# A two-block transformer on one core: the first block's mixer takes values first, then keys and queries head by head

## The chip, the cores and the metric
One Trainium2 chip, of which the kernel uses one core. The metric is the time of one execution on the device in microseconds (us). Engines are named PE (TensorE, matrix products), DVE (VectorE), ACT (ScalarE), POOL (GpSimd) and SP (SyncE, which issues loads).

## What is computed
`reference()` runs `first_block` and then `second_block` on 256 tokens of width 1024 (and, in the first block, 256 tokens of context). Each block has two layers. In every layer of the first block:

```python
lam = exp(sum(lam_q1 * lam_k1)) - exp(sum(lam_q2 * lam_k2)) + lam_init
h   = modulate(rms_norm(x, norm1_g[l]), mod[0], mod[1])   # mod: vectors from adaln(c, w_mod, b_mod)
ya  = chunk_gmlp(pa, P)                # gelu(u) * (w_s @ layer_norm(gelu(vg)) + b_s)
o   = blocked_diff_attn(q, k, v, lam)  # (softmax(q0 k0) - lam softmax(q1 k1)) v, 4 heads of 2 x 64
yb  = rms_norm(o, subln_g) * (1 - lam_init)
yc  = conformer_conv(pc, P)            # silu(layer_norm(dwconv31(a * sigmoid(g))))
x   = x + mod[2] * (concat([ya, yb, yc]) @ w_out[l])
x   = x + mod[5] * conv_ffn(modulate(rms_norm(x, norm2_g[l]), mod[3], mod[4]), P)
```

q and k are normalised per head and turned by an axial rotary embedding. In the first block's second layer (layer 1) the context gives only keys and values. The second block (layers 2 and 3) has a mixer of three kinds of attention and a SwiGLU. All products are in fp32.

## The kernel before
**Layout.** x stands feature-major in SBUF as 8 tiles of 128 features by 512 tokens (256 of x, 256 of context). An fp32 product is formed of three passes on rounded parts: high x high, high weights x low activations, low weights x high activations (L817, L818, L819; L844 for token-major products). A product of 128 output features over 8 tiles of inputs is thus 24 passes, and it is issued in two parts of 12.

**Weights.** They come in chunks of 2048 columns through a ring of four buffers (`load`, L1933, on SP's queue). Of each group of 1024 columns ACT makes the high part (`split`, L1047, row L1053) and DVE the low one (`split`, L1384, row L1389), two groups ahead.

**The order.** `Weave` (L225) writes one list of stages, and every engine walks this list from the front (`walk`, L748) and does what it has for each stage; semaphores do the rest. After each part of a product comes a "beat": each pending side task (a head's steps, the convolution's 31 taps, attention's steps, the modulation vectors) adds its next stage. A `drain` gives beats without products until no side task is left. So an engine never does a later stage before an earlier one, even when the earlier one waits.

**The first mixer** (`first_mixer`, L323). Products in this order: the convolution's gates and inputs, keys k0 to k3, queries q0 to q2 (layer 1: to q3), the four token groups of v, in layer 0 then q3, the two halves of u, and vg; then a drain and the output product. A head's steps are raw (ACT copies and squares the product), sum (PE), root (ACT's Sqrt, DVE's reciprocal), for k also norm, then rot and out; one step a beat. Attention is woven in from the third v product on: scores (PE, DVE maximum, ACT exponentials), mix (DVE), turn (PE transposes, ACT copies), values (PE, and a DVE copy at L1627). Each tap is two DVE instructions (L1505 for the first, L1509).

**Banks.** PSUM has four large and four small banks, each kind taken in turn (`Banks.take`, L559); who takes one waits until the taking four earlier has been drained. Products take large ones, a head's sum, scale and rot small ones.

**Modulation.** The shift, scale and gate vectors come from `mod` (L1406): DVE multiplies a 512 KB slab of w_modT with the activated conditions and sums, one instruction (L1413) per vector. POOL's queue brings the slabs into two buffers, modring (L1860). The first eight have buffers of their own. The eight vectors of the very first shift come from PE instead (`mods0`: L875, from w_mod).

**The start.** SP loads constants, x, context, the condition rows, w_mod, parameters and the ring; POOL's queue loads w_modT. ACT squares x tile by tile (L1064), PE sums the squares over features (L766, two passes for each matmul), then forms the first shift vectors (L875), DVE drains them (L1401), takes the reciprocal of the root (L1438), PE spreads it over the partitions (L773), and DVE and ACT write the normalised tiles (L1454, L1089, L1446).

**Norms.** Every norm ends with these last three rows, tile by tile, and the first product behind it takes each tile as it comes.

Of the kernel before, what the change touches and what calls it, by code (L numbers as in the profile page):

```python
# [96 lines left out]
def weights_plan():  # L97
# [27 lines left out]
    for layer in range(DEPTH):  # L125
# [3 lines left out]
        for c in range(2):  # L129
            pair(w, r(K0 + c * 2 * P, 2 * P), [("k", layer, 2 * c), ("k", layer, 2 * c + 1)])  # L130
        pair(w, r(Q0, 2 * P), [("q", layer, 0), ("q", layer, 1)])
        pair(w, r(Q0 + 2 * P, P), [("q", layer, 2)])
        if layer:
            pair(w, r(Q0 + 3 * P, P), [("q", layer, 3)])
        values(w, layer, "v", r(V0, H1 * V1))
        if layer == 0:
            pair(w, r(Q0 + 3 * P, P), [("q", layer, 3)])
# [86 lines left out]

class Weave:  # L225
# [15 lines left out]
    def product(self, key, then=()):  # L241
        for part in range(2):
            self.order.append(("product", GI[key], part))
            self.beat()
        if then:
            self.after.append(iter(then))

# [55 lines left out]
def attention(layer):  # L303

    items = diff_items(layer)
    last_of = {it: ("att_values", layer, it[2], it[3]) for it in items if it[4] == 1}
    squares = []
    for b, stages in enumerate(pipeline("att_scores", "att_mix", "att_turn", items, last_of)):
        out = []
        if b > 14 and squares:  # L310
            hd = squares.pop(0)
            out = [("sub_square", layer, hd), ("sub_sums", layer, hd)]
        squares += [s[2] for s in stages if s[0] == "att_values" and s[3] == (0 if layer else 1)]
        yield stages + out
# [4 lines left out]
def first_mixer(w, layer):  # L319
    gap = 1  # L320
    w.order.append(("norm", layer, 1))
    w.order.append(("lam", layer))
    for i in range(2):  # L323
        w.product(("conv_g", layer, i), [[("conv_gate", layer, i)]])
        w.product(("conv_a", layer, i), [[("conv_in", layer, i)]])

    def convolution():
# [4 lines left out]
        yield []  # L332
        for stage in ("conv_mean", "conv_centre", "conv_sums", "conv_root", "conv_norm"):
            yield [(stage, layer)]
            yield []
    w.beside.append(convolution())
    def heads(name, hds):
        names = ("qk_raw", "qk_sum", "qk_root") + ("qk_norm",) * (name == "k") + ("qk_rot", "qk_out")
        for hd in hds:
            w.product((name, layer, hd), apart(*((s, layer, name, hd) for s in names), idle=gap - 1))  # L340
    heads("k", range(H1))
    heads("q", range(H1 - 1 + layer))
    for c in range(4):
        if c == 2:
            w.beside.append(attention(layer))
        w.product(("v", layer, c), [[("v_out", layer)]] if c == 3 else ())
    heads("q", range(H1 - 1 + layer, H1))
    for i in range(2):
        w.product(("u", layer, i), [[("u_out", layer, i)]])
    for i in range(2):  # L350
        w.product(("vg", layer, i))
# [1774 lines left out]
```

## Time and profile before

| | before |
|---|---|
| median of 3 runs | 2216.83 us (2212.32 to 2217.84) |
| profiled execution | 2215.76 us, span 2214.4 us |
| PE busy | 1997.7 us, 90% |
| DVE busy | 1517.4 us, 69% |
| ACT busy | 903.8 us, 41% |
| POOL busy | 276.1 us, 12% |
| mean granted clock of PE | 0.944 |
| DMA | 354.29 MB, mean 160 GB/s |

How to read it: busy time is a sum over stages with different limits. The profile also lists the chain of work that ended last (which engine each stretch of the span waited for), groups of instructions by source line, and a timeline in which each instruction has its start, its duration and, in brackets, the idle time before it with the instruction that ended it. A granted clock of 1.0 is 2.4 GHz and 0.5 is 1.2 GHz.

### The profile page before, as it was taken

How to read it: one execution, taken by the hardware profiler on the slowest of the kernel's cores; microseconds unless marked ns; L12 is line 12 of the kernel's file. 1: busy time of each engine (PE TensorE's matmuls, PEld its weight loads, DVE VectorE, ACT ScalarE, POOL GpSimd, SP SyncE). 2: the span in 40 equal slices, each digit the busy share in tenths (PEclk: the TensorE clock that was granted, in tenths of full speed). 3: DMA queues.
4: the chain of work that ended last, by engine and by line, in shares of the span. 5: the costliest groups of instructions: out<-in, count | busy, mean ns of one | idle time of the engine just before them, and what ended most of it. 6: DMA issues, size and time to landing. Idle time of an engine off the chain costs nothing.

```text
span 2214.4 us, 30749 instructions
## 1 busy us (share of the span) xinstructions
PE 1997.7 (90%) x12376; PEld 1746.8 (79%) x12376; DVE 1517.4 (69%) x2742; ACT 903.8 (41%) x1513; POOL 276.1 (12%) x343
## 2 busy tenths in 40 slices
PE   4897658899899889877999899999999899999998
PEld 4775546587678768667999888878999788879998
DVE  4697678986677687789876557746546558646555
ACT  2332432333123234354554445634444445634443
POOL 1020000022122211001220110000220110001210
PEclk9999868799999989978999899999999899999999
DMA  8132113355766653335755333234455333244543
GB/s 332 67 133 102 50 57 122 126 190 178 263 239 221 233 194 127 130 106 214 284 202 198 140 144 115 96 143 161 178 183 196 122 135 132 87 151 153 190 168 137
DMA packets 70494, 354.29 MB, mean 160 GB/s; under 512 B 7504, under 2 KB 11984, under 8 KB 48080
## 3 DMA queue, kind: packets, MB, share of 16 engines
q1 hardware_dynamic: 43712, 255.32, 31.9%
q0 software_dynamic: 26640, 97.01, 12.2%
q8 instruction: 98, 1.61, 0.3%
q14 instruction: 44, 0.36, 0.0%
HBM read 351.24 MB, written 1.05 MB: 159 GB/s over the span
## 4 chain that ended last, share of the span: by engine, by line
PE 66%; DVE 21%; DMA 6%; ACT 3%; issue 2%; SPq 1%; POOL 0%; DVEq 0%; ACTq 0%
PE psum L817 17%; PE psum L818 16%; PE psum L819 16%; DVE sb_mod_scratch L1413 6%; DMA sb_modring<-w_modT 5%; PE psum L860 3%; PE psum L844 3%; DVE r_ring L1389 3%; PE psum L766 1%; DVE sb_tmp L1454 1%; PE psum L1013 1%; DVE sb_tmp L1509 1%; PE psum L875 1%; PE psum L1030 1%; DVE r_h_lo L1446 1%
## 5 line engine op out<-in xcount | busy, mean ns | idle before, releaser
L817 PE MATMUL psum<-r_h_hi,sb_hi 128*128 128x256 f32 (+1 forms) x2608 | 834.1, 320 | 49.0 <-DVE r_h_lo L1446 22.1
L819 PE MATMUL psum<-r_h_hi,r_ring 128*128 128x256 f32 (+1 forms) x2608 | 808.5, 310 | 0.0
L818 PE MATMUL psum<-r_h_lo,sb_hi 128*128 128x256 f32 (+1 forms) x2480 | 765.0, 308 | 0.0
L1053 ACT ACTIVATE sb_hi<-sb_ring 128x1024 fp32r<-128x1024 f32 (+3 forms) x490 | 478.2, 977 | 682.6 <-PE psum L819 625.8
L1389 DVE TENSOR_TENSOR r_ring<-sb_ring,sb_hi 128x1024 fp32r<-128x1024 f32 (+3 forms) x490 | 551.1, 1127 | 246.3 <-ACT sb_hi L1053 246.2
L817 PEld LDWEIGHTS psum<-r_h_hi,sb_hi 128*128 128x128 f32 x2608 | 502.3, 193 | 121.4 <-issue 52.2
L819 PEld LDWEIGHTS psum<-r_h_hi,r_ring 128*128 128x128 f32 x2608 | 502.9, 193 | 26.4
L818 PEld LDWEIGHTS psum<-r_h_lo,sb_hi 128*128 128x128 f32 x2480 | 479.6, 193 | 22.0
L1413 DVE SCALAR_TENSOR_TENSOR sb_mod_scratch<-sb_modring,sb_crow 128x1024 f32<-128x1024 f32 x224 | 290.7, 1298 | 81.5 <-DMA sb_modring<-w_modT 70.7
L817 PE MATMUL psum<-r_arena,sb_hi 128*128 128x256 f32 (+1 forms) x704 | 220.0, 313 | 14.3 <-DVE r_ring L1389 14.3
L818 PE MATMUL psum<-r_arena,sb_hi 128*128 128x256 f32 (+1 forms) x704 | 218.7, 311 | 0.0
L819 PE MATMUL psum<-r_arena,r_ring 128*128 128x256 f32 (+1 forms) x704 | 218.5, 310 | 0.0
L1866 POOL DMA_DIRECT2D sb_modring<-w_modT x176 | 96.7, 549 | 891.9 <-DVE sb_mod_scratch L1413 749.7
L1901 POOL TENSOR_TENSOR r_arena<-sb_tmp,r_arena 128x256 fp32r<-128x256 f32 (+1 forms) x88 | 119.9, 1362 | 611.3 <-ACT r_arena L1268 611.0
L817 PEld LDWEIGHTS psum<-r_arena,sb_hi 128*128 128x128 f32 x704 | 133.1, 189 | 26.9 <-DVE r_ring L1389 19.3
L819 PEld LDWEIGHTS psum<-r_arena,r_ring 128*128 128x128 f32 x704 | 133.2, 189 | 8.4
L818 PEld LDWEIGHTS psum<-r_arena,sb_hi 128*128 128x128 f32 x704 | 133.2, 189 | 7.7
L1689 DVE TENSOR_TENSOR sb_tmp<-sb_tmp,psum 128x256 f32<-128x256 f32 (+1 forms) x88 | 42.9, 487 | 51.3 <-PE psum L819 36.9
L1509 DVE SCALAR_TENSOR_TENSOR sb_tmp<-sb_arena,sb_params,sb_tmp 128x512 f32<-128x512 f32 (+1 forms) x120 | 76.4, 678 | 0.0
L844 PE MATMUL psum<-sb_hi,r_h_hi 128*128 128x512 f32 (+4 forms) x208 | 56.9, 375 | 19.8 <-ACT sb_arena L1149 10.0
L860 PE MATMUL psum<-sb_mix,sb_ring 128*128 128x256 f32 (+1 forms) x288 | 74.6, 401 | 0.0
L1089 ACT ACTIVATE r_h_hi<-sb_tmp,sb_mods 128x256 fp32r<-128x256 f32 x88 | 43.0, 506 | 68.0 <-DVE sb_tmp L1454 68.0
(246 smaller groups left out, 2056.6 us busy)
## 6 DMA issues: line engine op xcount, KB each, us to landing
sb_ring<-w_stream SPq DMA_DIRECT2D x174, 1024.0 KB, 4.8
sb_modring<-w_modT POOLq DMA_DIRECT2D x176, 512.0 KB, 4.4
sb_ring<-w_stream SPq DMA_DIRECT2D x64, 704.0 KB, 4.0
sb_arena<-w_mod SPq DMA_DIRECT2D x8, 512.0 KB, 12.8
sb_ring<-w_stream SPq DMA_DIRECT2D x4, 912.0 KB, 4.4
sb_ring<-w_stream SPq DMA_DIRECT2D x6, 512.0 KB, 3.6
sb_ring<-w_stream SPq DMA_DIRECT2D x4, 768.0 KB, 4.1
sb_ring<-w_stream SPq DMA_DIRECT2D x4, 640.0 KB, 3.8
```

The source lines that it names most:

```text
L817: mm(m.now[:, 0:n], hi[:, k, :], z_hi, start=begin, stop=False)
L818: mm(m.now[:, 0:n], hi[:, k, :], z_lo, start=False, stop=False)
L819: i = mm(m.now[:, 0:n], lo[:, k, :], z_hi, start=False, stop=end)
L844: i = mm(m.token_banks[tt][:, 0:ncol], z[:, tt * P:(tt + 1) * P], w[:, k, 0:ncol], start=begin, stop=end)
L860: i = mm(bank[:, 0:T], w[r0:r1, k, part * P:(part + 1) * P], m.mix[r0:r1, k, 0:T], start=n == 0, stop=n == 2)
L1053: act(m.high(grp), m.weights(grp)[0], ACT.Copy).then_inc(*highs.inc("hi", t))
L1089: act(m.h_hi_r[:, k, v * T:(v + 1) * T], m.half[10 + j % 4], ACT.Identity, bias=m.mod(layer, shift, k, v)).then_inc(*made.inc("h_high", la ...
L1389: tt(rounded, plain, m.high(grp).bitcast(F32), ALU.subtract).then_inc(*lows.inc("lo", t))
L1413: i = stt(m.mod_scratch[:], w[:, 0:D], 1.0, m.rows[min(vec, 1)][:], ALU.mult, ALU.mult, accum_out=m.mod(layer, which, k, vec % 2))
L1509: stt(y, a, m.p1("conv_w", 1, i * TAPS + d), y, ALU.mult, ALU.add).then_inc(*made.inc("tap", layer, d, i))
L1866: nc.gpsimd.dma_start(m.modring[n % 2][:], src).then_inc(*landed[n % 2].dma("mod_landed", n))
L1901: tt(lo, t, hi.bitcast(F32), ALU.subtract).then_inc(*made.inc("hid_low", layer, j))
```

## The change
1. **Start.** SP's order becomes constants, rows, two pairs of w_mod and w_modT slabs, x, context, five pairs, parameters, one weight chunk, the last pair, three chunks. The early w_modT slabs leave POOL's queue. PE forms the first shift vectors slab by slab as they land; POOL adds up the squares of x, so that PE sums one tile instead of eight, between the sixth and the seventh slab. The shift vectors are drained in two halves.
2. **The first mixer's order.** v comes first; then, head by head, k and q. Attention begins with head 2 and a wait of 1 beat (layer 0) or 7 beats (layer 1). v, u, vg and the second gate and input of the convolution are drained right behind their product (`now`). A head's sum, scale and rot take large banks. A value copy (now `att_kept`) comes a beat later than its product. The convolution's last steps stand in consecutive beats. The buffers of a head's raw, squares and cosines move. Three modulation vector pairs fewer stand in layer 0's drain, and one fewer ahead of tap 15; they come later.
3. **Two products behind a norm** (`pair`): the first gate and input of the convolution, and the first gate and value of each feed-forward stage, are formed tile by tile in turn, into two banks; the low split of the group after them is put off (`lows_plan`).

At the start, on SP (loads; `sb_crow` are the condition rows, `sb_arena`, `sb_mix` and `sb_h_lo` hold the early slabs, `sb_ring` the weights) and on PE (modulation from `w_mod` in `sb_arena`, sums with the ones of `sb_const`). SP before:

```order
L1939 DMA sb_const<-const 128x1371
L1940 DMA sb_x<-x 128x8x256
L1941 DMA sb_x<-ctx 128x8x256
L1943 DMA sb_crow<-rows 128x1024 x2
L1945 DMA sb_arena<-w_mod 128x1024 x8
L1952 DMA sb_params<-p 128x1711
L1936 DMA sb_ring<-w_stream 128x2048 x5
```

SP with the change:

```order
L2002 DMA sb_const<-const 128x1371
L2004 DMA sb_crow<-rows 128x1024 x2
L2012 DMA sb_arena<-w_mod 128x1024
L2014 DMA sb_arena<-w_modT 128x1024
...
L2007 DMA sb_x<-x 128x8x256
L2008 DMA sb_x<-ctx 128x8x256
...
L2020 DMA sb_params<-p 128x1711
L1999 DMA sb_ring<-w_stream 128x2048
...
L2014 DMA sb_h_lo<-w_modT 128x1024
L1999 DMA sb_ring<-w_stream 128x2048 x24
```

PE before, up to the first product's first tile:

```order
L766 MATMUL psum<-sb_const,sb_tmp 128x1 x32
L875 MATMUL psum<-sb_c_cols,sb_arena 128x2 x64
L773 MATMUL psum<-sb_const,sb_root_x 128x128 x4
L817 MATMUL psum<-r_h_hi,sb_hi 128x512
L818 MATMUL psum<-r_h_lo,sb_hi 128x512
```

PE with the change:

```order
L923 MATMUL psum<-sb_c_cols,sb_arena 128x2 x48
L796 MATMUL psum<-sb_const,sb_sqacc 128x1 x4
L923 MATMUL psum<-sb_c_cols,sb_arena 128x2 x16
L803 MATMUL psum<-sb_const,sb_root_x 128x128 x4
L864 MATMUL psum<-r_h_hi,sb_hi 128x512
```

The early w_modT slabs are now on SP's queue between the w_mod slabs, and the modulation stands ahead of the sums of x, which shrink from 32 matmuls to 4.

In layer 0's mixer under attention, on ACT (L1209, with the change L1263: a softmax's exponentials; L1219, L1273: copies of the turned probabilities; L1132, L1186: the root of a q head; L1137, L1191: of a k head; L1149: Gelu of u; L1053, L1101: a high split). Before, at the only root that stands there:

```order
L1219 ACTIVATE sb_arena<-psum 128x4x128
L1209 ACTIVATE sb_tmp,sb_cols<-psum,sb_cols,sb_q_scale 128x256 x2
L1053 ACTIVATE sb_hi<-sb_ring 128x1024
L1132 ACT_TABLE_LOAD
L1132 ACTIVATE sb_q_scale<-psum,sb_const 128x8
L1149 ACT_TABLE_LOAD
```

With the change, at the roots of q1 and k2:

```order
L1273 ACTIVATE sb_arena<-psum 128x2x128
L1263 ACTIVATE sb_tmp,sb_cols<-psum,sb_cols,sb_q_scale 128x512 x2
L1101 ACTIVATE sb_hi<-sb_ring 128x1024
L1186 ACT_TABLE_LOAD
L1186 ACTIVATE sb_q_scale<-psum,sb_const 128x8
L1175 ACTIVATE sb_mix<-psum 128x512
L1178 ACTIVATE sb_sqacc<-psum 128x512
...
L1263 ACT_TABLE_LOAD
...
L1191 ACT_TABLE_LOAD
L1191 ACTIVATE sb_root_k<-psum,sb_const 128x8
```

The roots of q1 to k3 and q3 now stand between exponentials, each with a table load before it and one after it, and the copy and square of the next head come behind the root; the whole program has 60 table loads on ACT instead of 47.

The diff, cut to its core:

```diff
@@ tables of products
-        for c in range(2):
-            pair(w, r(K0 + c * 2 * P, 2 * P), [("k", layer, 2 * c), ("k", layer, 2 * c + 1)])
...
         values(w, layer, "v", r(V0, H1 * V1))
+        for hd in range(H1):
+            pair(w, r(K0 + hd * P, P) + r(Q0 + hd * P, P), [("k", layer, hd), ("q", layer, hd)])
@@ Weave
-    def product(self, key, then=()):
+    def product(self, key, then=(), now=()):
         for part in range(2):
             self.order.append(("product", GI[key], part))
+            self.order += now if part else ()
             self.beat()
...
+    def pair(self, first, second, then, also):
+        for part in range(2):
+            self.order.append(("pair", GI[first], part))
+            self.beat()
+        self.after += [iter(then), iter(also)]
@@ attention
+    begin = 7 if layer else 1
+    yield from [[]] * begin
...
-        yield stages + out
+        yield kept + stages + out
+        kept = [("att_kept", *s[1:]) for s in stages if s[0] == "att_values"]
@@ first_mixer
+    w.pair(("conv_g", layer, 0), ("conv_a", layer, 0), [[("conv_gate", layer, 0)]], [[("conv_in", layer, 0)]])
+    w.product(("conv_g", layer, 1), now=[("conv_gate", layer, 1)])
+    w.product(("conv_a", layer, 1), now=[("conv_in", layer, 1)])
...
-    heads("k", range(H1))
-    heads("q", range(H1 - 1 + layer))
     for c in range(4):
-        if c == 2:
+        w.product(("v", layer, c), now=[("v_out", layer)] if c == 3 else ())
+    for hd in range(H1):
+        if hd == 2:
             w.beside.append(attention(layer))
-        w.product(("v", layer, c), [[("v_out", layer)]] if c == 3 else ())
-    heads("q", range(H1 - 1 + layer, H1))
+        for name, beats in (("k", (["raw"], ["sum"], ["root"], ["norm"], ["rot"], ["out"])),
+                            ("q", (["raw"], ["sum"], ["root", "rot"], ["out"]))):
+            w.product((name, layer, hd), [[("qk_" + s, layer, name, hd) for s in beat] for beat in beats])
     for i in range(2):
-        w.product(("u", layer, i), [[("u_out", layer, i)]])
+        w.product(("u", layer, i), now=[("u_out", layer, i)])
@@ feed-forward stages
+            if j == 0:
+                w.pair(("gate", layer, j), ("value", layer, j), gate, [[], []] + value)
+                continue
@@ PE: start
-            token_sums(bank, m.tmp[k % 4], 2 * T, ones[:, 0:1], k == 0, k == KT - 1).then_inc(*sums.inc("x_summed", k))
...
+            if k == KT - 2:
+                x_sums = bank_for("norm", 0, 1)
+                q.wait_ge(*at("x_squares"))
+                token_sums(x_sums, m.sqacc, 2 * T, ones[:, 0:1]).then_inc(*sums.inc("x_sums", 0, 1))
@@ PE: qk_sum (qk_norm and qk_rot alike)
-        bank = bank_for("qk_sum", layer, name, hd)
+        bank = bank_for("qk_sum", layer, name, hd, small=0)
@@ POOL: start
-        for n in range(EARLY_MODS + 2):
-            load(n)
+        for k in range(1, KT):
+            q.wait_ge(*at("x_square", k))
+            tt(m.sqacc[:], m.sqacc[:], m.tmp[k - 1][:], ALU.add).then_inc(*made.inc(*(["x_squares"] if k == KT - 1 else [])))
+            q.wait_ge(*made.now())
+        q.wait_ge(*at("mod_landed", EARLY_MODS - 1))
+        for n in range(2):
+            load(EARLY_MODS + n)
@@ SP: start
         for k in range(KT):
+            if k == 2:
+                dma(m.x[:, :, 0:T], a["x"]).then_inc(*inputs.dma())
+                dma(m.x[:, :, T:2 * T], a["ctx"]).then_inc(*inputs.dma("inputs"))
+            if k == KT - 1:
+                load_params(0)
+                load(0)
             dma(m.early[k], a["w_mod0"][k]).then_inc(*early[k].dma("early", k))
+            _, which, kt, _ = MODS[k]
+            dma(m.early[KT + k], a["w_modT"][which * KT + kt]).then_inc(*early_rows[k].dma("mod_landed", k))
```

## Rows read from the trace of the kernel before
**Rows 1.** The chain that ended last, share of the span by engine.

```profile
PE 66%; DVE 21%; DMA 6%; ACT 3%; issue 2%; SPq 1%; POOL 0%; DVEq 0%; ACTq 0%
```

**Rows 2.** DMA of 0 to 75 us: 40 slices' GB/s, total, issues with KB and median landing.

```profile
GB/s 26 281 328 380 403 402 395 401 395 395 405 380 401 418 419 413 409 409 412 436 426 419 419 424 419 170 13 0 0 0 0 0 0 0 0 0 0 0 0 4
DMA packets 5826, 18.38 MB, mean 245 GB/s; under 512 B 448, under 2 KB 2496, under 8 KB 5312
...
sb_ring<-w_stream SPq DMA_DIRECT2D x4, 1024.0 KB, 19.6
...
sb_modring<-w_modT POOLq DMA_DIRECT2D x2, 512.0 KB, 17.0
```

**Rows 3.** Timeline of the start: start us, us, engine, line, operation [idle before <- releaser].

```profile
30.66 13.79 PE L766 MATMUL psum<-sb_const,sb_tmp 128*128 128x1 f32 x64 [30.66 <-ACT sb_tmp L1064]
...
44.30 27.45 PE L875 MATMUL psum<-sb_c_cols,sb_arena 128*128 128x2 f32 x128
...
50.20 2.35 DVE L1389 TENSOR_TENSOR r_ring<-sb_ring,sb_hi 128x1024 fp32r<-128x1024 f32 x2
71.78 0.24 DVE L1401 TENSOR_TENSOR sb_mods<-psum,sb_const 128x8 f32<-128x8 f32 x2 [19.24 <-PE psum L875]
...
72.52 2.07 PE L773 MATMUL psum<-sb_const,sb_root_x 128*128 128x128 f32 x8 [0.77 <-DVE sb_root_x L1438]
74.63 1.26 DVE L1454 SCALAR_TENSOR_TENSOR sb_tmp<-sb_x,sb_acoef,psum 128x256 f32<-128x256 f32 x3 [2.17 <-PE psum L773]
```

**Rows 4.** Groups by line and shape, DVE, 88 to 360 us: count | busy, mean ns.

```profile
L1413 DVE SCALAR_TENSOR_TENSOR sb_mod_scratch<-sb_modring,sb_crow 128x1024 f32<-128x1024 f32 x55 | 67.4, 1225 | 3.7
...
L1567 DVE TENSOR_TENSOR sb_arena<-sb_arena,sb_tmp 128x256 f32<-128x256 f32 x7 | 3.0, 426 | 0.7
...
L1555 DVE SCALAR_TENSOR_TENSOR sb_tmp<-sb_tmp,sb_params,psum 128x256 f32<-128x256 f32 x4 | 1.9, 475 | 0.0
```

**Rows 5.** The same view for POOL over the whole span.

```profile
L1901 POOL TENSOR_TENSOR r_arena<-sb_tmp,r_arena 128x512 fp32r<-128x512 f32 x22 | 33.6, 1529 | 18.3 <-ACT r_arena L1268 18.1
```

**Rows 6.** Windows: us, busy (instructions) of PE, PEld, DVE, ACT, POOL; clock; DMA.

```profile
178.00:283.00 105.00, 74.93 (x352) 53.86 (x350) 77.92 (x163) 42.65 (x87) 5.09 (x9) 0.89 0.22 79
283.00:358.00 75.00, 41.77 (x179) 33.52 (x180) 49.40 (x115) 27.55 (x50) 3.76 (x7) 0.59 0.19 66
...
909.00:967.00 58.00, 47.26 (x234) 34.25 (x232) 45.41 (x99) 30.87 (x59) 1.77 (x4) 0.91 0.23 83
```

**Rows 7.** Timeline of DVE in layer 0's mixer: taps 15, 29, waits, first `out` split.

```profile
177.66 1.88 DVE L1509 SCALAR_TENSOR_TENSOR sb_tmp<-sb_arena,sb_params,sb_tmp 128x512 f32<-128x512 f32 x2
...
212.13 0.42 DVE L1627 COPY sb_mix<-psum 128x256 f32<-128x256 f32 x1 [7.92 <-PE psum L965]
...
238.29 0.20 DVE L1546 RECIPROCAL sb_q_scale<-sb_q_scale 128x8 f32<-128x8 f32 x1 [3.79 <-ACT sb_q_scale L1132]
...
265.10 0.42 DVE L1627 COPY sb_mix<-psum 128x256 f32<-128x256 f32 x1 [9.10 <-PE psum L965]
...
282.98 1.41 DVE L1509 SCALAR_TENSOR_TENSOR sb_tmp<-sb_arena,sb_params,sb_tmp 128x512 f32<-128x512 f32 x2
...
313.08 0.42 DVE L1627 COPY sb_mix<-psum 128x256 f32<-128x256 f32 x1 [9.50 <-PE psum L965]
...
358.53 1.23 DVE L1389 TENSOR_TENSOR r_ring<-sb_ring,sb_hi 128x1024 fp32r<-128x1024 f32 x1 [0.26 <-ACT sb_hi L1053]
```

**Rows 8.** Timeline of PE: bank waits in the mixers of layers 0 and 1.

```profile
205.69 0.76 PE L817 MATMUL psum<-r_h_hi,sb_hi 128*128 128x512 f32 x1 [8.28 <-ACT sb_arena L1143]
...
929.81 0.55 PE L817 MATMUL psum<-r_h_hi,sb_hi 128*128 128x256 f32 x1 [7.34 <-ACT sb_arena L1143]
```

**Rows 9.** Timeline of ACT at the root of q3, layer 0.

```profile
236.69 1.28 ACT L1132 ACT_TABLE_LOAD   x1
237.99 0.27 ACT L1132 ACTIVATE sb_q_scale<-psum,sb_const 128x8 f32<-128x8 f32 x1
```

**Rows 10.** Timeline of PE behind the second norm of layer 1.

```profile
1037.10 0.58 PE L817 MATMUL psum<-r_h_hi,sb_hi 128*128 128x256 f32 x1 [5.50 <-DVE r_ring L1389]
```

More of the change, by code:

```diff
@@ L222, with lows_plan @@
 SPLITS_AT = split_plan()
+def lows_plan():
+    out = [[[], list(now)] for now in SPLITS_AT]
+    for n, grp in enumerate(GROUPS):
+        if grp.key[0] in ("conv_a", "value") and grp.key[2] == 0:
+            out[n + 1][0] += out[n][1]
+            out[n][1] = []
+    return out
+LOWS_AT = lows_plan()
 class Weave:
@@ L821, in product, with pair @@
             i.then_inc(*products.inc("group", gi))
+    def pair(gi, part):
+        grps = GROUPS[gi:gi + 2]
+        if part == 0:
+            m.pair_banks = [bank_for(*grp.key, small=0) for grp in grps]
+        ks = parts_of(grps[0], part)
+        for k in ks:
+            for grp, bank in zip(grps, m.pair_banks):
+                q.wait_ge(*at("lo", grp.split))
+                _, lo = m.weights(grp)
+                hi, n = m.high(grp), width_of(grp)
+                z_hi, z_lo = activations(grp, grp.k0 + k)
+                mm(bank[:, 0:n], hi[:, k, :], z_hi, start=part == 0 and k == ks[0], stop=False)
+                mm(bank[:, 0:n], hi[:, k, :], z_lo, start=False, stop=False)
+                i = mm(bank[:, 0:n], lo[:, k, :], z_hi, start=False, stop=part == 1 and k == ks[-1])
+                if part == 1 and k == ks[-1]:
+                    i.then_inc(*products.inc("group", GI[grp.key]))
     def token_product(gi, part):
@@ L897, in qk_norm @@
     def qk_norm(layer, name, hd):
[L898 removed]
+        bank = bank_for("qk_scale", layer, hd, small=0)
         q.wait_ge(*at("k_wide", layer, hd))
@@ L1070, in product, with pair @@
         for t in SPLITS_AT[gi] if part == 0 else ():
+            split(t)
+    def pair(gi, part):
+        for t in SPLITS_AT[gi + part]:
             split(t)
@@ L1361, in branch_out @@
         act(m.h_hi_r[:, j, 0:T], m.half[3 * (j % 2)], ACT.Copy).then_inc(*made.inc("y_high", layer, j))
-    stages = dict(start=start, product=product, norm=norm, final=final, lam=lam, row=row, conv_gate=conv_gate, qk_raw=qk_raw,
+    stages = dict(start=start, product=product, pair=pair, norm=norm, final=final, lam=lam, row=row, conv_gate=conv_gate, qk_raw=qk_raw,
                   qk_root=qk_root, v_out=v_out, u_out=u_out, vg_out=vg_out, vg_norm=vg_norm, gmlp=gmlp,
@@ L1451, in norm @@
             seg = slice(vec * T, (vec + 1) * T)
+            if (layer, which, j) == (0, 1, 6):
+                mods0(1)
             if j >= 4:
@@ L1958, in product, with pair @@
             load(c + RING)
+    def pair(gi, part):
+        product(gi + 1, part)
     def load_next_params(layer):
@@ L1975, in final @@
         q.wait_ge(*at("stored"))
-    stages = dict(start=start, product=product, params=load_next_params, rel=load_rel, final=final)
+    stages = dict(start=start, product=product, pair=pair, params=load_next_params, rel=load_rel, final=final)
     walk(order, stages)
```

141 lines of the change are left out of this document (65 added, 76 removed).

## The prediction
> **What bounds the kernel now.** I first read the chain of waits: TensorE carries 66% of the span and VectorE 21% [rows 1], so a microsecond counts where one of these two is the last to finish, and the table of windows has to say which one that is, stage by stage. Four stretches matter.
>
> The first is the start. The DMA engines bring 18.38 MB in some 48 us and idle afterwards [rows 2], but the first normalised tile appears on VectorE only at 74.63 us [rows 3]. The timeline shows why: TensorE sums the squares of x from 30.66 us in 64 passes (13.79 us), and only then, from 44.30 us, forms the first modulation vectors in 128 passes (27.45 us); VectorE is done with everything else at 52.6 us and idles 19.24 us for them [rows 3].
>
> The second is layer 0's mixer under attention, 178 to 283 us: VectorE is busy 77.92 of 105 us, TensorE 74.93 [rows 6]. Neither is full: VectorE sits out waits of 7.92, 3.79 and 9.10 us [rows 7], and TensorE one of 8.28 us for a bank that ScalarE drains late [rows 8]. The third is the tail of that mixer, 283 to 358 us, with VectorE busy 49.40 of 75 us, TensorE 41.77 at a granted clock of 0.59 [rows 6]: a chain of short dependent steps. The fourth is layer 1's mixer, which has one bank wait of 7.34 us [rows 8].
>
> **The change, term by term.** The sum is made against the profiled execution, 2215.76 us.
>
> *Start.* On the queue the last early load (w_modT of k=7) now lies behind all of the start's 18.38 MB but three weight chunks of 1.05 MB and the two modring loads of 0.52 MB, that is behind 14.2 MB. Adding up the GB/s slices of 1.875 us, 14.2 MB have landed at 37.8 us [rows 2]. Behind it VectorE needs two vectors of 1.23 us [rows 4], the two low splits (2.35 us), 0.74 us from the drain of the vectors to the reciprocal and 2.11 us for TensorE's spread [rows 3]: 45.9, say 46.4 us instead of 74.63, **-28.2 us**. Nothing else is later by these rows: x and ctx land at about 16 us (5.95 MB into the order), GpSimd's seven adds of 1.53 us [rows 5] end near 30, TensorE's six modulation blocks before the x sums take 6 x 3.43 us (27.45/8) and end near 32, the eight passes 1.7 us, and the last block near 41; its half is wanted only at the seventh tile of the norm. Bounds: -30 us if the low splits fit in earlier; -22 us if GpSimd's adds take twice that row and the queue loses a tenth of its rate.
>
> *Layer 0, until tap 15.* All the same 13 products precede tap 15, but the head work of k1 to k3 and q1, q2 moves behind it, and one modulation vector pair (2.5 us) goes. A k head costs VectorE two steps of 0.475 and two of 0.43 (1.8 us), a q head 0.86 [rows 4]. VectorE could win 2.5 + 7.1 us; but its first root now waits until ten products are through instead of six, so I take **-4 us** (bounds -9.6 and -2.5).
>
> *Layer 0, tap 15 to tap 29.* Before: 177.66 to 282.98, 105.3 us for 14 beats [rows 7]. Taking out the three waits of 20.8 us leaves 84.5; the moved heads add 7.1: 91.6, or 6.5 us a beat. The old waits go because v and u are drained right behind their product. New ones come: five of these beats now hold the root of a head between softmax exponentials. What such a beat costs stands in the one that has it before: the exponentials of the beat before, a high split, a table load of 1.28 us, the root, and VectorE waits 3.79 us [rows 7, 9]. Five of them are 19 us. The next product on TensorE takes its large bank from the head whose copy and square stand behind that root on ScalarE, so TensorE starts later still. No row shows how much of that VectorE feels; it lies between nothing and 4.5 us a beat (the bank wait of 8.28 us [rows 8] less the 3.79), and I take 1.5 us, 7.5 us in all, near the lower end because VectorE needs that product two beats later. 91.6 + 19 + 7.5 = 118.1 against 105.3: **+13 us**. Bounds: -13.7 if all waits are covered; +31.8 if each of the five waits like the longest one, 9.10 us.
>
> The Trainium skill bears on this term ("ScalarE: Activation LUTs", "Table sets: the hidden batching unit"): it says to group activations that share a table set and not to alternate exp and sqrt, and its section "What ACT_TABLE_LOAD costs" prices a switch at 1283 ns of load plus some 1380 ns of drain. The rows agree on the load (1.28 us) but show no drain: the root begins 1.30 us after the load's start [rows 9]. With the skill's drain the 13 table loads that the changed program has more would cost 18 us more than I count.
>
> *Layer 0, the tail.* 75.5 us before [rows 7]. Three modulation pairs fewer stand in it (4 for 7): VectorE's 49.4 us become 41.8. Its idle 25.6 us lie in 14 drain beats; now there are 8, and the longest, a value copy waited for 9.50 us [rows 7], is deferred by a beat. Scaled by beats, 14.6 us are left: 56.4, **-19 us** (bounds -7.6, if only the vectors count, and -33, if no idle time is left).
>
> *Layer 1's mixer.* Attention starts at tap 21 instead of 18; three beats are 36 matmuls at 0.20 us (47.26 us for 234 [rows 6]), +7.3; the bank wait of 7.34 us [rows 8] goes. **0 us** (bounds -8, if the late start is covered by fewer drain beats; +12, if two roots cost 3.8 us each and two thirds of the bank wait stay).
>
> *Products two by two behind a norm.* TensorE waits for each tile there, and two products fill the gaps of one; but the next product waits for its low split, made after the norm. In layer 0 and the two of the second block I take 2 us each, **-6 us** (bounds 0, and -8 if each saves a whole part, 12 passes of 0.21 us by the 74.93 us for 352 [rows 6]). Layer 1 gives nothing: TensorE waits 5.50 us for a split that stands behind VectorE's rotary tables [rows 10]. Modulation vectors pushed into the feed-forward stages cost nothing: TensorE is the bound there, 66% of the chain [rows 1].
>
> Sum: -28.2 - 4 + 13 - 19 + 0 - 6 = **-44 us**, 2171.6 us; the median of the runs stands 1.1 us above the profiled execution, so **2173 us**.
>
> **Rivals.**
> *Smooth heads.* ScalarE has its roots done before VectorE asks. Then tap 15 to 29 is -13.7 instead of +13, tap 15 itself -9.6 instead of -4: 2141; with layer 1 at -8, 2133. For it: ScalarE is busy only 42.65 of 105 us [rows 6]. Against: the one root of before that stands between exponentials did stop VectorE [rows 7]. Chance 0.19.
> *Dear heads.* The five beats wait 9.1 us each (+31.8 instead of +13) and layer 1 takes part of its +12: 2192 to 2200. For it: two such waits stand in the trace [rows 7]. Against: both were for drains that the change moves forward. The skill's table rule, were its drain real here, would end at the same place, 2191. Chance 0.15.
> *The start does not come forward.* If the loads of one queue land together instead of in turn, all sixteen modulation vectors (20 us) stand behind 40 us, and the gain is about 8 us: 2193. Against: the two modring loads, the last that GpSimd issued, landed 17 us after their issue, while the transfers ran on to 48 us [rows 2]. Chance 0.05.
> *Slower.* TensorE's bank waits at every head drop its clock to the lower of its two levels through both attention stretches. It is granted 0.89 and 0.91 there, and 0.59 in the tail where it waits often [rows 6]. At 0.5 the busy 74.93 us become 133, with five 6 us waits 163 instead of 118, and layer 1's 47.26 become 86 instead of 65: +45 and +21, 2239 us. It takes the whole gain once the granted clock of both falls under about 0.58. Chance 0.04.
>
> **How the numbers follow.** The forecast has 0.57. The range takes it with its bounds, the nearer half of the smooth case and most of the dear one: 2142 to 2200. Some 0.3% (6.6 us) is what a measurement of this kernel can tell from no change. Every case but the last is faster by more; 0.03 goes to two dear cases coming together: faster 0.93, same 0.03, slower 0.04.
>
> **What would show it.** Right: the first normalised tile at 45 to 48 us; tap 29 about 9 us later behind it than the 208.35 us of before; VectorE waits of 3 to 5 us for roots between exponentials; tap 29 to the first low split of the output product in 53 to 60 us. Wrong: a first tile later than 52 us; no root wait above 1 us under attention (then smooth), or bank waits of 8 us and more at heads (then dear, and with a clock below 0.6 there, slower).

## The result, and the profile after
The changed kernel takes **2198.17 us** (median of 4 runs, 2191.0 to 2200.86) against 2217.03 us (4 runs, 2212.32 to 2217.84): a ratio of **0.9913 [0.9894, 0.9932]**. It is faster, by 18.9 us, where 44 were forecast. The profiled execution of the changed kernel is the fastest of its four, 2191.0 us with a span of 2189.7; against the profiled execution of before (span 2214.4) that makes 24.7 us, and the stages below add up to that. The other 6 us lie between profile and median: the profiled execution is 7.2 us below the median here, and 1.1 us below it before.

A stage is measured from the first normalised tile of a norm (before L1454, now L1515) to that of the next, and layer 0's mixer is cut at taps 15 and 29 (L1509, now L1570) and at the first low split of its output product (L1389, now L1443).

| us | before | after | difference | forecast |
|---|---|---|---|---|
| start | 74.63 | 47.98 | -26.7 | -28.2 |
| layer 0's mixer, norm to tap 15 | 103.03 | 93.92 | -9.1 | -4 |
| tap 15 to tap 29 | 105.32 | 124.19 | +18.9 | +13 |
| tap 29 to the output product | 75.55 | 56.03 | -19.5 | -19 |
| output product to the next norm | 51.10 | 50.08 | -1.0 | |
| layer 0's feed-forward | 408.30 | 409.60 | +1.3 | -2 |
| layer 1's mixer | 202.94 | 213.02 | +10.1 | 0 |
| layer 1's feed-forward | 209.62 | 217.33 | +7.7 | 0 |
| layers 2 and 3 and what follows | | | -6.4 | -4 |

So layer 0's mixer came out as forecast in its sum (-10.7 for -10), the start nearly so, and most of the 19 us that are missing in the profile went in layer 1 (17.8 us over its forecast). A single stage of a single profile is not exact to a microsecond: over the profiles of the changed kernel and its eight variants below, whose order is the same in these two places, the tail (tap 29 to the output product) lasts 56.0 to 56.7 us in three and 59.1 in six, and layer 0's feed-forward 409.6 to 417.8 us. Layer 1's mixer repeats better: 213.0, 212.2 and 212.0 us in after, roots_copied and reciprocal_late.

The chain that ended last, by engine, beside [rows 1]; TensorE has given some of its share to VectorE:

```profile
PE 63%; DVE 24%; DMA 6%; ACT 4%; issue 2%; SPq 1%; POOL 0%; DVEq 0%; ACTq 0%
```

The start, in the timeline of several engines, answers to [rows 3]:

```profile
13.32 1.23 DVE L1471 SCALAR_TENSOR_TENSOR sb_mod_scratch<-sb_arena,sb_crow 128x1024 f32<-128x1024 f32 x1
...
20.39 14.71 POOL L1928 TENSOR_TENSOR sb_sqacc<-sb_sqacc,sb_tmp 128x512 f32<-128x512 f32 x7 [19.94 <-ACT sb_tmp L1111]
...
22.99 2.17 DVE L1471 SCALAR_TENSOR_TENSOR sb_mod_scratch<-sb_arena,sb_crow 128x1024 f32<-128x1024 f32 x1
...
35.15 1.86 PE L796 MATMUL psum<-sb_const,sb_sqacc 128*128 128x1 f32 x8 [0.87 <-POOL sb_sqacc L1928]
...
40.17 1.22 DVE L1471 SCALAR_TENSOR_TENSOR sb_mod_scratch<-sb_h_lo,sb_crow 128x1024 f32<-128x1024 f32 x1
...
47.98 1.26 DVE L1515 SCALAR_TENSOR_TENSOR sb_tmp<-sb_x,sb_acoef,psum 128x256 f32<-128x256 f32 x3 [2.17 <-PE psum L803]
```

The 19.24 us for which VectorE waited for the first shift vectors are gone; the last early slab is used at 40.17 us, and the norm starts 7.8 us behind it.

The windows of tap 15 to tap 29, of the tail, and of layer 1 under attention answer to [rows 6]:

```profile
142.00:266.00 124.00, 87.05 (x410) 63.57 (x408) 88.13 (x185) 59.04 (x110) 11.24 (x15) 0.82 0.16 57
266.00:320.00 54.00, 35.27 (x171) 29.15 (x172) 39.95 (x95) 21.75 (x42) 2.15 (x4) 0.72 0.18 63
884.00:937.00 53.00, 37.08 (x192) 26.65 (x192) 39.46 (x87) 32.44 (x57) 4.11 (x6) 0.84 0.15 51
```

In the first of them VectorE is busy 88.13 us and idle 36. What ended its waits there (view of waits: us in total, times, longest):

```profile
DVE sb_q_scale L1607 <- ACT sb_q_scale L1186: 12.7, 3, 4.2
DVE sb_cols L1669 <- PE psum L995: 12.5, 6, 3.8
DVE sb_root_k L1610 <- ACT sb_root_k L1191: 7.6, 2, 3.8
```

The two rows for roots make 20.3 us in five waits (forecast 19), and the waits for scores 12.5 us (forecast 7.5). How they hang together stands in the timeline of one beat of a k head:

```profile
165.49 0.56 ACT L1263 ACTIVATE sb_tmp<-psum,sb_cols,sb_q_scale 128x256 f32<-128x256 f32 x1 [5.04 <-DVE sb_cols L1671]
...
166.59 1.05 ACT L1101 ACTIVATE sb_hi<-sb_ring 128x1024 fp32r<-128x1024 f32 x1
...
167.66 1.28 ACT L1191 ACT_TABLE_LOAD   x1
168.95 0.27 ACT L1191 ACTIVATE sb_root_k<-psum,sb_const 128x8 f32<-128x8 f32 x1
169.25 0.20 DVE L1610 RECIPROCAL sb_root_k<-sb_root_k 128x8 f32<-128x8 f32 x1 [3.79 <-ACT sb_root_k L1191]
...
169.83 0.61 ACT L1178 ACTIVATE sb_sqacc<-psum 128x512 f32<-128x512 f32 x1
170.58 0.77 PE L847 MATMUL psum<-r_h_hi,sb_hi 128*128 128x512 f32 x1 [10.12 <-ACT sb_sqacc L1178]
...
176.04 0.75 DVE L1669 TENSOR_REDUCE sb_cols<-psum 128x1 f32<-128x256 f32 x2 [3.85 <-PE psum L995]
```

This is a **ring** through four engines. ScalarE's exponentials wait for VectorE's maxima. Behind them in ScalarE's order stand a high split, the table load and the root; VectorE stands at L1610 until the root is there. Behind the root stands the square of the next head, which drains a large bank (L1178). TensorE waits 10.12 us for that bank, its next scores come that much later, and VectorE's next maxima wait for them. In [rows 8] the longest such wait was 8.28 us, once; now there are two near 10 us in this stage (the other is 9.31 us at 211.63).

Layer 1 has the same ring once. The root wait is VectorE's, the bank wait TensorE's:

```profile
885.70 0.78 ACT L1263 ACTIVATE sb_tmp<-psum,sb_cols,sb_q_scale 128x512 f32<-128x512 f32 x1 [7.76 <-DVE sb_cols L1671]
...
889.88 0.20 DVE L1610 RECIPROCAL sb_root_k<-sb_root_k 128x8 f32<-128x8 f32 x1 [4.22 <-ACT sb_root_k L1191]
890.63 0.55 PE L847 MATMUL psum<-r_h_hi,sb_hi 128*128 128x256 f32 x1 [9.56 <-ACT sb_sqacc L1178]
```

### The profile page after: what moved, and what is told of

It is laid out like the page before. It is cut to its first block, busy times and chain, and to the rows that moved or that the text cites. A ratio compares the mean times of both kernels' runs of the same rounds, so it can differ in the third digit from the quotient of the medians.

```text
span 2189.7 us, 30662 instructions
## 1 busy us (share of the span) xinstructions
PE 1971.2 (90%) x12320; PEld 1725.4 (79%) x12320; DVE 1524.8 (70%) x2744; ACT 917.4 (42%) x1526; POOL 284.3 (13%) x342
## 4 chain that ended last, share of the span: by engine, by line
PE 63%; DVE 24%; DMA 6%; ACT 4%; issue 2%; SPq 1%; POOL 0%; DVEq 0%; ACTq 0%
PE psum L847 16%; PE psum L849 15%; PE psum L848 15%; DVE sb_mod_scratch L1471 7%; DMA sb_modring<-w_modT 6%; PE psum L891 4%; DVE r_ring L1443 3%; PE psum L907 3%; DVE sb_tmp L1570 2%; DVE sb_tmp L1515 1%; PE psum L1061 1%; PE psum L1078 1%; DVE r_h_lo L1505 1%; DVE sb_cols L1669 1%; PE psum L1052 1%
## 5 line engine op out<-in xcount | busy, mean ns | idle before, releaser
L847 PE MATMUL psum<-r_h_hi,sb_hi 128*128 128x256 f32 (+1 forms) x2512 | 791.8, 315 | 60.8 <-ACT sb_sqacc L1178 34.8
L849 PE MATMUL psum<-r_h_hi,r_ring 128*128 128x256 f32 (+1 forms) x2512 | 772.0, 307 | 0.0
L1101 ACT ACTIVATE sb_hi<-sb_ring 128x1024 fp32r<-128x1024 f32 (+3 forms) x490 | 477.4, 977 | 638.9 <-PE psum L849 572.2
L848 PE MATMUL psum<-r_h_lo,sb_hi 128*128 128x256 f32 (+1 forms) x2384 | 728.1, 305 | 0.0
L1443 DVE TENSOR_TENSOR r_ring<-sb_ring,sb_hi 128x1024 fp32r<-128x1024 f32 (+3 forms) x490 | 552.2, 1130 | 244.9 <-ACT sb_hi L1101 244.8
L847 PEld LDWEIGHTS psum<-r_h_hi,sb_hi 128*128 128x128 f32 x2512 | 479.5, 191 | 126.5 <-issue 61.2
L849 PEld LDWEIGHTS psum<-r_h_hi,r_ring 128*128 128x128 f32 x2512 | 478.8, 191 | 24.9
L848 PEld LDWEIGHTS psum<-r_h_lo,sb_hi 128*128 128x128 f32 x2384 | 454.7, 191 | 21.3
L1471 DVE SCALAR_TENSOR_TENSOR sb_mod_scratch<-sb_modring,sb_crow 128x1024 f32<-128x1024 f32 x224 | 290.4, 1297 | 79.6 <-DMA sb_modring<-w_modT 67.7
L1315 ACT ACTIVATE sb_tmp<-sb_tmp 128x512 f32<-128x512 f32 (+1 forms) x44 | 23.1, 525 | 136.0 <-DVE sb_tmp L1741 136.0
L1570 DVE SCALAR_TENSOR_TENSOR sb_tmp<-sb_arena,sb_params,sb_tmp 128x512 f32<-128x512 f32 (+1 forms) x120 | 77.4, 690 | 0.0
L907 PEld LDWEIGHTS psum<-sb_mix,sb_ring 128*128 128x128 f32 (+1 forms) x288 | 49.4, 188 | 24.7 <-issue 18.6
```

Source lines behind the costliest of these rows:

```text
L847: mm(m.now[:, 0:n], hi[:, k, :], z_hi, start=begin, stop=False)
L848: mm(m.now[:, 0:n], hi[:, k, :], z_lo, start=False, stop=False)
L849: i = mm(m.now[:, 0:n], lo[:, k, :], z_hi, start=False, stop=end)
L907: i = mm(bank[:, 0:T], w[r0:r1, k, part * P:(part + 1) * P], m.mix[r0:r1, k, 0:T], start=n == 0, stop=n == 2)
L1101: act(m.high(grp), m.weights(grp)[0], ACT.Copy).then_inc(*highs.inc("hi", t))
L1443: tt(rounded, plain, m.high(grp).bitcast(F32), ALU.subtract).then_inc(*lows.inc("lo", t))
```

## Experiments
The theory after the result: the ring of bank and root costs the mixers what they lost, and the modulation vectors that the new order pushes behind the mixer cost layer 1's feed-forward its 7.7 us. Rivals: the products two by two lengthen the feed-forward; the root's table switch costs more than its load; the order of attention itself is at fault. All ratios below are to the kernel before on the same chip; differences to after are differences of medians over several chips, on which the kernel before itself has medians of 2216.6 to 2221.2 us.

### The new start alone, and with the pairs
*start_only* is the kernel before with the changed start (POOL adds the squares, loads by need, the shift vectors in two halves). *start_and_pairs* adds to that the products two by two:

```diff
-    for i in range(2):
-        w.product(("conv_g", layer, i), [[("conv_gate", layer, i)]])
-        w.product(("conv_a", layer, i), [[("conv_in", layer, i)]])
+    w.pair(("conv_g", layer, 0), ("conv_a", layer, 0), [[("conv_gate", layer, 0)]], [[("conv_in", layer, 0)]])
+    w.product(("conv_g", layer, 1), [[("conv_gate", layer, 1)]])
+    w.product(("conv_a", layer, 1), [[("conv_in", layer, 1)]])
...
+            if j == 0:
+                w.pair(("gate", layer, j), ("value", layer, j), gate, [[], []] + value)
+                continue
```

> The kernel before with the new start alone (order of the loads, modulation before the sums of x, POOL's adds, two half drains); old order of the mixer, no pairs. Theory A (the terms of the change stand side by side): the first normalised tile comes at 48 us instead of 74.6, all later stages last as before, 2190 us, 26 us faster than before. Rival B (the early start is partly given back, because loads or modulation vectors are then missing later): the gain at the end is under 20 us, above 2197 us, and the first mixer's stretch from norm to norm is longer than the 335 us of before.

> As start_only, with the products two by two behind the norms; the mixers keep the old order, so that the modulation vectors stay almost where they were. Theory A (the feed-forward stage of layer 1 is 7.7 us longer in the changed kernel because five modulation vectors were pushed into it, which VectorE feels there): that stage lasts 205 to 209 us against 209.6 before, layers 2 and 3 save 4 and 2 us as in the changed kernel, and the whole takes 2181 us. Rival B (pairs themselves lengthen that stage, through the low split that is put off): it lasts 215 us or more, and the whole takes 2189 us or more.

*start_only*: 2195.05 us, 0.9899 [0.9866, 0.9932]. The start ends at 48.08 us, 26.6 earlier; the median has 22.4 us of that. That lies between the two theories (26, or under 20). The stages behind last as before within 1 us, except layer 0's, 2.8 us longer in the mixer and 4.3 in the feed-forward, and the very last, 1.9 us longer; since layer 0's feed-forward varies by 8 us among profiles with the same stages, this is no verdict on the start.

*start_and_pairs*: 2187.77 us, **0.9868 [0.9840, 0.9897]**. Layer 1's feed-forward takes 210.97 us (start_only 210.54): the pairs don't lengthen it, and the rival falls. Nor do they shorten it, so that the 205 to 209 us of theory A are missed, and the whole stays 7 us above its 2181; layer 2's feed-forward is 1.6 us shorter. By medians the pairs give 7.3 us, but the intervals of the two kernels overlap. By medians this kernel is some 10 us faster than the full change (the two intervals just touch): taken as a whole, the new order of the first mixer, which was to bring 10 us net, loses about that.

### The modulation vectors earlier
```diff
-    yield from one_each([("mod", m) for m in MODS_OF[3]], 2)
+    last = [("mod", m) for m in MODS_OF[3]]
+    yield from one_each(last[:3], 2)
+    yield from one_each(last[3:17])
+    yield from one_each(last[17:], 2)
```

> The changed kernel with 14 of layer 3's modulation vectors one a beat from layer 1's first v product on, instead of one every three beats; so nine fewer stand in layer 1's feed-forward stage. Theory A: that stage falls from 217.3 to 208 us or less, layer 1's mixer gets 0 to 3 us longer, and the whole is 6 to 10 us faster than the changed kernel. Rival B (pairs or the tables lengthen the stage): it stays above 214 us. Rival C (VectorE has no room in the mixer): the mixer gets longer by as much as the stage gains.

2199.33 us, 0.9929 [0.9901, 0.9956], no change from after. Layer 1's feed-forward has 213.28 us for 217.33, not the 208 of theory A, and its mixer rises by 6.3 (213.02 to 219.28), as rival C has it. Nor is the fall of 4 us clear: the eight kernels with after's 25 vectors in that stage, after among them, take 212.8 to 219.6 us there in their profiles; the three with the old mixer (before, start_only, start_and_pairs) take 209.6 to 211.0. So the new order does lengthen the stage, but that fewer vectors shorten it is not shown. How vectors can cost anything behind a norm, where TensorE is the bound, shows in TensorE's waits for low splits in that stage, without the first product's, in the order before, start_and_pairs, after, vectors_early:

```profile
PE psum L817 <- DVE r_ring L1389: 3.6, 4, 1.7
```
```profile
PE psum L844 <- DVE r_ring L1440: 4.6, 6, 1.3
```
```profile
PE psum L847 <- DVE r_ring L1443: 8.6, 10, 1.8
```
```profile
PE psum L850 <- DVE r_ring L1446: 6.0, 8, 1.8
```

The four kernels have 20, 22, 25 and 16 vectors in this stage. A vector stands ahead of a low split on VectorE, and the split waits with it. In after, three of the ten waits (2.9 us) stand behind a vector that had to wait for its slab, as in the rows below; six (5.5 us) stand behind a vector that only ran its 1.2 us:

```profile
1060.29 1.22 DVE L1443 TENSOR_TENSOR r_ring<-sb_ring,sb_hi 128x1024 fp32r<-128x1024 f32 x1
1063.62 1.22 DVE L1471 SCALAR_TENSOR_TENSOR sb_mod_scratch<-sb_modring,sb_crow 128x1024 f32<-128x1024 f32 x1 [2.11 <-DMA sb_modring<-w_modT]
...
1064.77 1.22 DVE L1443 TENSOR_TENSOR r_ring<-sb_ring,sb_hi 128x1024 fp32r<-128x1024 f32 x1
```

So the mechanism is there, and its size in after is 5.0 us of the 7.7 (8.6 less 3.6). Another 1.7 us is the wait of the first product for its split behind the norm, 7.24 us where [rows 10] has 5.50, and 1.0 is TensorE's busy time (197.3 us for 196.3). But the number of vectors does not give the size: with 16 of them these waits are 6.0 us, with 22 they are 4.6. With the same 25, the stage goes with VectorE's waits for slabs: 2.4 us of them in the shortest (reciprocal_late, 212.8 us), 6.0 us in the longest (banks_and_late, 219.6). What makes a slab late was not tried.

### Opening the ring at the bank: small banks for a k head
```diff
 def qk_norm(layer, name, hd):
-    bank = bank_for("qk_scale", layer, hd, small=0)
+    bank = bank_for("qk_scale", layer, hd)
...
 def qk_rot(layer, name, hd):
-    bank = bank_for("qk_rot", layer, name, hd, small=0)
+    bank = bank_for("qk_rot", layer, name, hd, small=int(name == "k"))
```

> The changed kernel with a k head's scale and rot on the small banks again, so that the four large banks turn more slowly and no product waits for the copy and square of the head just before it. Theory A (the ring TensorE, bank, ScalarE, root is what makes attention long): TensorE's waits of 9 to 10 us on ScalarE's squares go, tap 15 to 29 of layer 0 falls from 124 to some 108 us, tap 21 to 29 of layer 1 from 54 to some 46, and the whole is 15 to 25 us faster; VectorE's waits of 3.8 to 4.2 us for roots stay. Rival B (VectorE's waits for the root alone set the beat): under 5 us.

**2178.6 us, 0.9832 [0.9801, 0.9863]**, 19.6 us below after. Tap 15 to 29 takes 114.1 us (after 124.2), taps 18 to 29 of layer 1 64.4 (68.2). These two fall by less than theory A had it (108 us; taps 21 to 29 of layer 1 take 52.9 us for the 46 expected), the whole as it had it. VectorE's waits in tap 15 to 29:

```profile
DVE sb_q_scale L1607 <- ACT sb_q_scale L1186: 12.7, 3, 4.2
DVE sb_root_k L1610 <- ACT sb_root_k L1191: 7.6, 2, 3.8
DVE sb_cols L1669 <- PE psum L995: 1.4, 3, 0.6
```

The waits for roots are to the tenth those of after; the waits for scores fall from 12.5 to 1.4 us. These 11.1 us account for the 10.1 us of the stage: the bank was the price of that row, and TensorE's waits of 9 to 10 us for the square are gone with it. The change had moved a head's sum, scale and rot from small to large banks, of which there are four; a k head then takes three of them beside the one of its product, and the taking four earlier is the head that ScalarE still has to square.

### Opening the ring at the root, in two ways
*roots_copied* puts a copy in place of the square root, so that no table is loaded for a head; the square root of the heads' norms is left out of what is computed. *reciprocal_late* keeps the root and moves VectorE's reciprocal of it to the end of its beat, behind the other work of that beat.

```diff
-            i = act(m.q_scale[...], bank[:, 0:n // QK1], ACT.Sqrt, bias=m.c("eps64", 1), scale=1.0)
+            i = act(m.q_scale[...], bank[:, 0:n // QK1], ACT.Copy, scale=1.0)
...
-            i = act(m.roots["k"][...], bank[:, 0:8], ACT.Sqrt, bias=eps, scale=1.0 / QK1)
+            i = act(m.roots["k"][...], bank[:, 0:8], ACT.Copy, scale=1.0 / QK1)
```
```diff
-    return w.order
+    out, held = [], []
+    for stage in w.order:
+        if stage[0] in ("product", "pair"):
+            out += held
+            held = []
+        out.append(stage)
+        if stage[0] == "qk_root":
+            held.append(("qk_inv",) + tuple(stage[1:]))
+    return out
```

> The changed kernel with a Copy in place of the heads' Sqrt on ScalarE, which needs no other table: it leaves out the square root of q's and k's norms, the reciprocal stays. Theory A (a root costs by its place behind the exponentials and the high split, of which the two table loads are 1.28 us each, with no drain): VectorE's waits for a root fall from 4.2 and 3.8 to about 2.9 and 2.5 us, tap 15 to 29 of layer 0 falls by 6 to 10 us, the whole by 8 to 14. Rival B (the rule of 1.38 us of drain behind each load): ten switches fewer under attention in layer 0 are worth 26 us there, the whole 30 us or more. Rival C (the bank ring alone): under 4 us.

> The changed kernel with VectorE's reciprocal of a head's root moved to the end of its beat, behind the tap, the mix and the maxima of the scores; banks as in the changed kernel. Theory A (TensorE's large banks close the ring as well): VectorE's waits at the reciprocal go, but it then waits for the scores, since TensorE still waits 7 to 10 us for the square; tap 15 to 29 of layer 0 saves 0 to 8 us, the whole 0 to 12. Rival B (the root wait on VectorE is the whole cost): 20 us in layer 0 and 8 in layer 1.

*roots_copied*: 2185.57 us, 0.9862 [0.9829, 0.9896], 12.6 us below after. Each of VectorE's waits is 1.5 us shorter, 2.28 us for the 3.79 of the beat above:

```profile
164.21 0.17 ACT L1190 ACTIVATE sb_root_k<-psum 128x8 f32<-128x8 f32 x1
164.41 0.20 DVE L1609 RECIPROCAL sb_root_k<-sb_root_k 128x8 f32<-128x8 f32 x1 [2.28 <-ACT sb_root_k L1190]
```

That is the load of 1.28 us, 0.10 us by which a copy is shorter, and hardly more. In tap 15 to 29 the three rows of waits become 8.1, 11.3 and 4.6 us, 8.8 less in all, and the stage is 8.8 us shorter (115.4). The larger part of a root's wait is that it stands behind exponentials and a split.

*reciprocal_late*: 2203.27 us, 0.9951 [0.9936, 0.9966], a miss: no gain, rather 5 us more than after, and tap 15 to 29 takes 125.7 us. The waits for roots are gone from VectorE, and the waits for scores are longer by all of it:

```profile
DVE sb_cols L1677 <- PE psum L1003: 30.1, 6, 8.9
```

VectorE now comes to the maxima early and waits there, because TensorE still waits for the square of the head:

```profile
168.69 0.77 PE L855 MATMUL psum<-r_h_hi,sb_hi 128*128 128x512 f32 x1 [9.99 <-ACT sb_sqacc L1186]
...
174.32 0.76 DVE L1677 TENSOR_REDUCE sb_cols<-psum 128x1 f32<-128x256 f32 x2 [8.29 <-PE psum L1003]
```

30.1 us are what the three rows of after make together, less 2.7 (12.7 + 12.5 + 7.6 = 32.8): this wait, taken out of the ring, moved to the next member.

### Both at once
*banks_and_late* has the edits of banks_apart and reciprocal_late.

> banks_apart and reciprocal_late together. Theory A (two waits in one ring: the bank on TensorE and the root on VectorE): the two waits are both gone, tap 15 to 29 of layer 0 falls from 114 (banks_apart) to 98 to 104 us, near the 92 us of work that the prediction counted, tap 18 to 29 of layer 1 from 64 to some 58; the whole 12 to 20 us below banks_apart. Rival B (ScalarE's chain is the bound by itself): less than 5 us below banks_apart.

**2167.68 us, 0.9782 [0.9759, 0.9805]**: 30.5 us below after, 11 below banks_apart (12 to 20 were expected), 49 below before. The reciprocal that gave nothing alone gives 11 us once the bank is free. Tap 15 to 29 takes 104.1 us, with its windows and VectorE's longest group of waits:

```profile
143.00:247.00 104.00, 89.38 (x417) 65.15 (x416) 87.56 (x186) 58.58 (x109) 12.25 (x15) 0.87 0.19 63
```
```profile
DVE sb_cols L1677 <- PE psum L1003: 8.4, 6, 3.4
```

TensorE and VectorE do the same work as in the 124 us of after. Layer 1's mixer falls to 200.1 us (after 213.0, before 202.9), so its +10.1 us were the ring too; banks_apart alone has 207.9. No kernel run is told apart from it as faster; its variant below with a later attention matches it.

### Where attention begins in layer 1
The rival that the order of attention is at fault: its first beat in layer 1 was moved, in the changed kernel and in banks_and_late.

```diff
-    begin = 7 if layer else 1
+    begin = 11 if layer else 1
```

*earlier_in_layer1* has 5 in that place.

> The changed kernel with attention of layer 1 begun four beats later, behind the last head's steps, so that no root stands between its exponentials; layer 0 as in the changed kernel. Theory A (layer 1's extra 10 us are the ring of bank and root): TensorE's wait of 9.6 us for ScalarE's square there goes, tap 18 to 29 falls from 68 to 50 to 56 us; the drain behind it grows from 29 to some 42 us, for four beats more; the mixer ends near 207 to 213 us. Rival B (the 10 us are the late start, three beats behind the old order): the mixer is longer by four more beats, 222 us or more.

> banks_and_late with attention of layer 1 begun four beats later (11 instead of 7), behind all roots. Theory A (ring open, nothing left to gain from keeping roots and exponentials apart): layer 1's mixer grows from 200 to 205 to 212 us. Rival B (the roots between exponentials still cost): it falls below 198 us.

> banks_and_late with attention of layer 1 begun two beats earlier (5 instead of 7), the earliest that the order of the heads allows. Theory A (with the ring open, a late start costs the beats that then stand in the drain): layer 1's mixer falls from 200 to 195 to 198 us, the whole by 2 to 5. Rival B (more roots between exponentials cost as much): no change.

*late_in_layer1* (the changed kernel, 11): 2191.73 us, 0.9872 [0.9843, 0.9902], 2 runs. The ring does not close there any more: no wait of VectorE for a root is among its longest, and TensorE's for the square is 3.5 us instead of 9.56. Taps 18 to 29 take 47.7 us instead of 68.2, the drain behind them 46.3 instead of 29.1, the mixer 210.45 in all: 2.6 us saved of the 10.1. *later_in_layer1* (banks_and_late, 11): 2166.33 us, 0.9755 [0.9732, 0.9778], 5 runs; the mixer takes 203.06 us. *earlier_in_layer1* (banks_and_late, 5): 2169.89 us, 0.9775 [0.9750, 0.9800]; 203.62. Theory A of late_in_layer1 is met by its mixer (207 to 213), and rival B (222 or more) falls. With the ring open the beginning makes no difference that these runs can tell, and with the ring closed a later one helps by little at most, since the drain grows: the order is not what cost layer 1 its time. Both other theories A missed: the later beginning did not bring the mixer to 205 us or more, and the gain of 2 to 5 us that was expected of the earlier one did not come (rival B: no change).

## Why the prediction was right or wrong
Of the 25 us between 2173 and 2198.17, 19 stand in the profiles, nearly all in the two steps called wrong below; the other 6 are the term for the median, 1.1 us above the profiled execution before and 7.2 us after.

**Right: the start.** 47.98 us for the 45.9 to 46.4 worked out from the queue's rates. The last early slab landed some 39.7 us in (issued at 21.43, 18.3 us to landing) and was used at 40.17 instead of 37.8, and the rest of the path was as counted: 7.8 us behind it, for terms that add up to 7.7 (the 45.9 has 8.1 for them).

**Right in its sum and its mechanism: layer 0's mixer.** Until tap 15 nearly all of the moved head work came out as gain: -9.1, close to the far bound of -9.6, where -4 was taken because of the first root, which then held VectorE for 2.18 us only (at 119.01). Tap 15 to 29 was +18.9 for +13: the five roots waited 20.3 us for the 19 counted, the bank cost 12.5 us for 7.5. The sum of those two misses, 6.3 us, is that of the term, 5.9. That this and the 5.1 us gained until tap 15 cancel is luck. The tail, scaled by its beats, was -19.5 for -19; in the six profiles with 59.1 us it is -16.4.

**Wrong: "Layer 1's mixer ... 0 us".** It was +10.1. The step that failed is that the ring of root and bank, priced for layer 0 beat by beat, was left out of layer 1's value and kept for its upper bound only (+12, two roots at 3.8 us and part of the bank wait). The trace shows exactly this: two root waits of 4.2 us and a bank wait of 9.56 us. The old bank wait of 7.34 us [rows 8], for v's copies (L1143), did go; the longer one, for a head's square, came in its place. Opened at both places, the mixer loses 12.9 us.

**Wrong: "Modulation vectors pushed into the feed-forward stages cost nothing: TensorE is the bound there".** Together with the pairs, for which -6 us were taken, that came to +3.1 over the four feed-forwards of the two profiles (+1.3, +7.7, -4.2 and -1.7). Of these, layer 1's (longer) and layer 2's (193.1 to 196.5 us for 198.1) go the same way in every profile of the changed kernel and its variants. The step that failed is that TensorE as the bound makes VectorE's work there free: that says what TensorE's own instructions cost, not what a late queue that feeds it does. VectorE had vectors, some of them waiting for slabs, ahead of low splits, and TensorE waited 5.0 us more for these. That fewer vectors would undo it is not shown. The pairs themselves gave 1.4 us in layer 0's mixer against start_only (tap 0 at 36.89 instead of 38.33 us behind the norm; before has 36.47, so nothing is gained on it) and 1.6 us in layer 2's feed-forward, and none in layer 1's, as forecast.

**The rivals.** "Smooth heads" fell with the first root wait. The time lies where "dear heads" put it (2192 to 2200), but only in part for its reason: its sign, bank waits of 8 us and more at heads, came (10.12, 9.31 and 9.56 us), but no root waited 9.1 us, and most of the loss is in layer 1. The clock fell where TensorE waits, from 0.89 to 0.82 [rows 6], far from the 0.58 at which "slower" would have decided (0.56, when its sum is made again).

**The table switch.** The root starts 1.30 us after its load's start, at 168.95 after 167.66, as in [rows 9], and leaving the heads' loads out gave 12.6 us by medians (2 runs) and 8.8 us in tap 15 to 29. "ScalarE: Activation LUTs" of the Trainium skill, "What ACT_TABLE_LOAD costs", adds a drain of some 1380 ns to a switch; no row here shows one. Its advice to group activations by table ("Table sets: the hidden batching unit") holds by the load alone.

**Open.** Why slabs come later in one profile than in another, and with it how much of layer 1's feed-forward is the vectors' own cost, stays open. It reaches further than that stage. Layer 0's feed-forward takes 409.6 us in after and 417.8 in reciprocal_late with the same stages; TensorE is busy 384.1 and 385.0 us of it, and VectorE waits 62.3 and 73.9 us for slabs, in after:

```profile
DVE sb_mod_scratch L1471 <- DMA sb_modring<-w_modT: 62.3, 36, 4.2
```

## What to carry to other kernels
When in-order engines wait for one another in a ring, a single wait taken out may only move to the next member (no gain for the reciprocal alone, 20 us for the bank alone), and the whole ring opened paid more than its parts (30 us); so follow a wait back until it comes to itself, and look there for the shared buffer. A mechanism priced in one stage is to be priced in each stage that it enters. And work on an engine that is not the bound is only free if neither it nor what it may wait for, such as a transfer, stands ahead of what feeds the bound.

## What was not expected of the hardware
While POOL adds squares at the start, VectorE's modulation product (L1471) takes 2.12 us (three with a mean of 2117 ns from 18 to 30 us) instead of the 1.23 us at 13.32 us, and POOL's adds take 2.03 us in the mean, where the first of them, before VectorE's vectors start again, takes 1.27:

```profile
L1471 DVE SCALAR_TENSOR_TENSOR sb_mod_scratch<-sb_mix,sb_crow 128x1024 f32<-128x1024 f32 x3 | 6.4, 2117 | 0.2
```
```profile
L1928 POOL TENSOR_TENSOR sb_sqacc<-sb_sqacc,sb_tmp 128x512 f32<-128x512 f32 x7 | 14.2, 2034 | 20.4 <-ACT sb_tmp L1111 19.9
```

Each is slowed while the other runs, and they start in turn: POOL at 24.15 and 26.36 us, VectorE at 22.99, 25.27 and 27.41. "GPSIMD Engine Reference" of the Trainium skill, "1. Specifications", says that GpSimd shares its SBUF interfaces with VectorE, with contention for VectorE's instructions with two SBUF inputs; L1471 is such a one, and the trace agrees. Here it cost 0.4 us at most: the last slab landed some 39.7 us in, and VectorE, which goes from vector to vector from 21.72 us on, began on it at 40.17.
